# Delta rule's preparation: all products of keys with keys are issued ahead of the gate products

### What is the reference?

```python
def gdn_chunked(q, k, v, g, beta, s0, need_out):
    ...
    diff = Gc[..., :, None] - Gc[..., None, :]
    dec_strict = jnp.where(strict, jnp.exp(jnp.where(strict, diff, 0.0)), 0.0)
    a_mat = jnp.eye(CHUNK, dtype=f32) + bc[..., None] * jnp.einsum('nbhid,nbhjd->nbhij', kc, kc) * dec_strict
    ...
    sol = lax.linalg.triangular_solve(a_mat, rhs, left_side=True, lower=True, unit_diagonal=True)
    ...
    def step(s, xs):
        ...

def gdn_output(o, gate, gdn_norm_g):
    ...
    y = rms_norm(o, gdn_norm_g) * jax.nn.silu(gate.reshape(B, L, GDN_HEADS, GDN_DV))

# gate is a slice of the columns of modulate(x, norm1_g, sh1, sc1) @ w_in
```

### What was edited?

TensorE issues the key products of all 20 units first and then the 64 gate products. ScalarE correspondingly evicts gate products only after its last exponential, instead of two of them after the exponentials of units 4 and 13.

```diff
-            n = 0
+            for n in range(2 * TA):
+                keys_keys(n)
             for h in range(GH):
                 if h % 2 == 0:
                     pe.wait_ge(s_w[h // 2], 16 * 4)
@@
                     for k in range(KD):
-                        i = KD * g + k
                         ins = nc.tensor.matmul(ps[:, 6 + g % 2, :], w[:, h // 2, k, (h % 2) * P:(h % 2 + 1) * P],
                                                hT[:, k, LC + 512 * r:LC + 512 * r + 512], start=(k == 0), stop=(k == KD - 1))
-                        if n < 2 * TA and i >= (3 * n) // 2:
-                            keys_keys(n)
-                            n += 1
                     ins.then_inc(gate_mm, 1)
@@
                 ins.then_inc(dec, 1)
-                if n == 4 or n == 13:
-                    gate_out(n // 13)
-            for g in range(2, 2 * GH):
+            for g in range(2 * GH):
                 gate_out(g)
```

### Where does the old version spend its time?

The page is one execution under the profiler, slowest core; times in us unless marked ns, Lnnn a source line. Parts: engine busy times, 40 slices in busy tenths (PEclk is TensorE's granted clock), DMA queues, the critical chain, the costliest instruction groups (busy, mean ns, idle before and its releaser), DMA issues. The chain is left out here.

```text
span 3519.0 us, 38439 instructions
## 1 busy us (share of the span) xinstructions
PE 3257.9 (93%) x14240; PEld 1864.4 (53%) x14240; DVE 2241.1 (64%) x3666; ACT 905.9 (26%) x1793; POOL 842.3 (24%) x700
## 2 busy tenths in 40 slices
PE   7998999977996599999988999999899799999999
PEld 2446765546853233333334564355444688887443
DVE  4727844766465666666648778899476877776510
ACT  3006733433521111111113233233411222221000
POOL 0003410035700011010001100143330566664000
PEclk9999999988997799999999999999999899999999
DMA  7400000034343588888854032212312112221600
GB/s 265 172 0 25 1 14 24 25 110 113 97 156 158 186 337 347 338 348 338 322 194 149 30 71 93 66 63 73 134 41 103 60 67 72 72 72 69 254 24 36
DMA packets 204827, 450.59 MB, mean 128 GB/s; under 512 B 73449, under 2 KB 111497, under 8 KB 191953
## 3 DMA queue, kind: packets, MB, share of 16 engines
q1 hardware_dynamic: 195218, 416.67, 33.0%
q0 software_dynamic: 8272, 29.38, 2.8%
q10 hardware_dynamic: 1152, 2.10, 0.2%
HBM read 392.03 MB, written 54.89 MB: 127 GB/s over the span
## 5 line engine op out<-in xcount | busy, mean ns | idle before, releaser
L3976 PE MATMUL psum<-arena 128*128 128x256 f32 x2156 | 479.7, 384 | 20.4 <-ACT arena L4063 15.3
L3976 PEld LDWEIGHTS psum<-arena 128*128 128x128 f32 x2156 | 412.7, 192 | 87.4 <-ACT arena L4063 22.5
L2045 PE MATMUL psum<-arena 128*64 128x512 f32 x896 | 395.6, 599 | 1.1 <-ACT arena L2126 1.1
L2046 PE MATMUL psum<-arena 128*64 128x512 f32 x896 | 395.6, 599 | 0.0
L2045 PEld LDWEIGHTS psum<-arena 128*64 128x64 f32 x896 | 120.7, 138 | 247.1 <-issue 242.1
L4301 PE MATMUL psum<-arena 128*128 128x512 f32 x512 | 221.8, 595 | 7.8 <-DMA arena<-hid_scratch 7.8
L2075 PE MATMUL psum<-arena 128*128 128x512 f32 x512 | 227.5, 601 | 1.1 <-ACT arena L2163 1.1
L771 PE MATMUL psum<-arena 128*128 128x512 f32 (+1 forms) x512 | 198.3, 540 | 1.1 <-PEq L486 1.1
L3327 POOL TENSOR_SCALAR arena<-arena 128x128 f32<-128x128 f32 (+7 forms) x64 | 112.9, 1776 | 339.6 <-DVE arena L3363 339.6
L3237 PE MATMUL psum<-arena 128*128 128x512 f32 x400 | 183.8, 602 | 3.5 <-ACT arena L3299 3.2
L500 POOL TENSOR_TENSOR arena<-arena 128x1280 f32<-128x1280 f32 x32 | 93.0, 2906 | 369.5 <-DVE arena L618 369.5
(11 more groups left out here) (620 smaller groups left out, 5933.6 us busy)
## 6 DMA issues: line engine op xcount, KB each, us to landing
arena<-in_w_gate_dram SPq DMA_DIRECT2D x32, 2048.0 KB, 9.5
arena<-in_w_up_dram SPq DMA_DIRECT2D x32, 2048.0 KB, 15.0
arena<-in_w_down_dram SPq DMA_DIRECT2D x32, 2048.0 KB, 13.2
arena<-in_w_mod_dram SPq DMA_DIRECT2D x11, 2048.0 KB, 8.1
arena<-gd_rows SPq DMA_DIRECT2D x56, 256.0 KB, 4.1
hid_scratch<-arena SPq DMA_DIRECT2D x21, 512.0 KB, 2.8
arena<-in_w_in_dram SPq DMA_DIRECT2D x5, 2048.0 KB, 18.5
arena<-in_w_ffn_gate_dram SPq DMA_DIRECT2D x5, 2048.0 KB, 8.6
```

The costliest lines, as they stand in the source:

```text
L2045: nc.tensor.matmul(ps[lo, bank, :], left[:, k], right["gate"][:, k], start=first and k == 0, stop=last and k == 3, skip_group_check=not first)
L2046: ins = nc.tensor.matmul(ps[hi, bank, :], left[:, k], right["up"][:, k], start=first and k == 0, stop=last and k == 3, skip_group_check=no ...
L3976: ins = nc.tensor.matmul(out, l[:, k], r[:, k], start=first and k == 0, stop=k == 1, skip_group_check=not first)
```

### How long did it take before?

| | |
|---|---|
| median of 3 runs | 3516.66 us (3514.31 to 3522.12) |
| span of the profiled execution | 3519.0 us |
| TensorE matmul busy over the span | 3257.9 us (93%) |
| VectorE busy over the span | 2241.1 us (64%) |
| 740 to 750 us: PE, DVE, POOL busy; granted clock | 10.00, 3.84, 6.25 us; 1.00 |
| 790 to 800 us: PE, DVE, POOL busy; granted clock | 10.00, 9.13, 0.00 us; 1.00 |
| 820 to 830 us: PE, DVE, POOL busy; granted clock | 5.99, 9.52, 9.21 us; 0.64 |
| waits, 700 to 830 us: VectorE's product (L1426) for key products | 6.7 us in 6 waits |
| waits, 700 to 830 us: the same for ScalarE's exponential | 19.0 us in 7 waits |

### What was expected?

The prediction took the row-buffer ring to pace the key phase and the gate products' end to delay the recurrence: +25 us moved behind, -7 us gained, so +18 us, 3535 us, range 3527 to 3541 us.

### Did it help?

New time over old: 1.0068, so slower.

The changed kernel takes 3542.89 us (median of 4 runs, 3539.05 to 3548.33); the kernel before took 3517.51 us in the same runs (3514.31 to 3522.12). The ratio is 1.0068, 95% interval 1.0053 to 1.0082, so it is slower by 18.6 to 28.8 us, 24 us in the middle (25.4 us by the two medians).

What follows compares the result with a forecast made beforehand.

Steps and rivals of the forecast that it cites:

- 25 us of TensorE's work would move behind the key phase: TensorE, key phase: 58 of 128 gate instructions, 25 us, now done there at almost no cost, go behind it.
- their end is on the path: Gate products end 17 to 20 us later, near 828 us; VectorE waits for it before zeroing states, then computes inverse columns.
- nothing behind the stage gives the delay back: Recurrence and after: it starts later by the whole delay, and nothing behind it has a reserve to return it.
- the key phase gives 5 to 8 us back: Key phase: ScalarE's two evictions and VectorE's 6.7 us of waits for TensorE go, gaining 5 to 8 us.
- The sum: Whole kernel: +25 us of moved gate products less 7 us gained gives +18 us, or 3535 us.
- the ring of row buffers: Key phase: four row buffers pace the units, one turn about 7.4 us for four units, 1.85 us a unit.
- near its pace: Key phase: the ring already runs near its own pace, so only 5 to 8 us are taken as gain.
- The way to the other side: Rival: ring alone near 1.27 us a unit, key phase ends some 15 us earlier, 3515 us; faster by over 0.2%: 0.03.

### Why was the prediction right in its direction and wrong in its size?

The main cause of the slower time: TensorE had 29 of the 64 gate products done in the gaps between the key products, since the key products of a unit must wait for a PSUM bank that VectorE frees after row load, mask and exponential. With all key products ahead, TensorE stands idle in those gaps (27.9 us idle in front of key products instead of 3.1 us, 9.7 us of the new sum being the stage's start), and all 64 gate products stand behind them. They end 23.2 us later, counted from the stage's start. VectorE's zeroing of the states waits for that end, and the recurrence over the chunks for both: its first update comes 23.1 us later. The program got 24 us slower by the ratio of the runs (18.6 to 28.8 us), and 3542.89 against 3517.51 us by the medians.

**That 25 us of TensorE's work would move behind the key phase (the stretch of the 20 units' key products): right.** Of the 128 gate instructions 58, of 0.43 us each, had been done before the last key unit. After the change the stretch from the last key unit to the last gate product is 56.2 us instead of 30.2 us, 26.0 us more. The 1.0 us above the sum lies in the first gate products, which began at the lower clock: the first 25 instructions take 12.04 us, 0.48 us each, and the granted clock from 775 to 780 us is 0.50, the 1.2 GHz level, after a stretch in which TensorE was busy for 0.43 of 5 us (770 to 775 us). With 16 of the 64 gate products put back between the first key units, and nothing else, the zeroing of the states came 12.4 us earlier and the kernel took 3534.5 us, some 10 us less by the ratios.

**That their end is on the path, with VectorE's later columns behind it: right.** VectorE's wait for the gate products grew from 3.7 to 16.9 us, and 24.6 us pass from there to the recurrence's first update, as before (24.7 us). With the 20 columns of block inverses that stood behind the wait done ahead of it, the changed kernel took 3531.52 us: some 11 us of the loss came back without touching TensorE's order. In the kernel before, the same edit gave 3516.19 us, 3.8 us less than the 3519.96 us beside it; there the wait to fill was only 3.7 us. What stays between the two is 15.3 us by the medians and 13.1 us in the traces at the recurrence's first update, where VectorE now waits 7.0 us for TensorE: that is what the later end costs through TensorE itself.

**That nothing behind the stage gives the delay back: right.** In the two traces the recurrence's first update is 24.2 us later and its last 24.6 us later; 1.0 us of both is an earlier start of the whole stage in the kernel before.

**That the key phase gives 5 to 8 us back: wrong, and this is the step that failed.** From the stage's start to the last key unit on TensorE it got 2.8 us shorter, and from VectorE's first product to its last 2.2 us (43.7 against 45.9 us). The sum should have read +26.0 - 2.8 = +23.2 us, where it read +25 - 7 = +18 us. The prediction had priced the gain by the 6.7 us that VectorE spent waiting for key products. They shrank to 3.4 us, but a wait that is taken away shortens a chain only as far as no other ends next, and two others did. The first is GpSimd's (POOL) wait in front of unit 12's mask (start us, us, work [idle before <-releaser]):

```profile
760.32 1.26 POOL L1152 TENSOR_TENSOR arena<-arena 128x512 f32<-128x512 f32 x1 [6.33 <-DMA arena<-gd_rows]
...
759.34 1.26 POOL L1152 TENSOR_TENSOR arena<-arena 128x512 f32<-128x512 f32 x1 [6.38 <-DMA arena<-gd_rows]
```

The first row is the kernel before, the second the changed one. By unit 11 VectorE's products had gained 4.1 us. At unit 12 GpSimd waits 6.4 us for its rows in both kernels, as their load stands in SyncE's queue behind eight block stores, which wait for VectorE's transposes of units 0 to 7; those ended only 2.4 us earlier, and 2.0 us of the gain were left. With the stores issued behind two more row loads, that wait fell to 2.3 us, another of 3.9 us came two units later, and the kernel took 3542.89 us, no less. With row loads 12 to 16 taken out of that queue, unit 14 was reached 4.1 us sooner, and all of it was lost by unit 15: VectorE waited 2.1 us for the first group's blocks, and four of its column operations took 2.65 us longer beside GpSimd's masks. That kernel took 3544.81 us. The second limit is VectorE itself. From unit 15's product to the last it works without a pause, 12.3 us before and 12.1 to 12.3 us in the three kernels with the new order, so that no row and no key product that comes earlier shortens this stretch. The trace of before showed both limits.

The pace that the prediction gave the ring of row buffers, 1.85 us a unit, was read off the first turn alone. The kernel before took 2.4 us a unit over all 20 (45.9 us for 19 steps). At 1.85 us the phase would have lost 10.8 us, so the "near its pace" on which the 5 to 8 us rested did not follow from that figure. Of the rest of the miss, 1.0 us is the gate products' start at the lower clock, and 0.9 us is the base, which was 3517.51 us in the comparison instead of 3516.66 us; what is left lies within the spread of the runs.

**The way to the other side, a ring at GpSimd's 1.27 us a unit, did not occur:** 19 steps took 43.7 us from product to product, 2.3 us each. At 1.27 us they would have taken 24.1 us, 21.8 us less than before, more than the 15 us that the prediction put there.

### What carries over to other kernels?

When independent work sits in the gaps of a chain paced by buffers, count what it fills: its duration is added wherever its end is waited for, here 26.0 us for 29 gate products, and 0.78 us came back for each one returned to a gap. Only the little that the chain itself was waiting for it is gained. To price that gain, follow the chain past the wait that goes to the one that ends next, and look for stretches in which an engine works without a pause: what arrives earlier there gains nothing. Here 3.3 of 6.7 us of waits went, and the chain got 2.2 us shorter. Work that needs nothing of a late producer belongs ahead of the wait for it on its engine: here it was worth some 11 us with the long wait and 4 us with the short one.

### What did the runs show of the hardware?

VectorE's column operations of 128x30 to 128x84 took 0.2 to 0.3 us with GpSimd idle, and up to 1.2 us with a mask of GpSimd beside them. In the run with ScalarE's row loads:

```profile
765.18 0.20 DVE L1410 TENSOR_TENSOR arena<-arena 128x30 f32<-128x30 f32 x1
765.22 3.71 POOL L1153 TENSOR_TENSOR arena<-arena 128x512 f32<-128x512 f32 x3 [2.14 <-DMA arena<-gd_rows]
765.42 1.14 DVE L1411 TENSOR_TENSOR arena<-arena 128x30 f32<-128x30 f32 x1
766.59 1.19 DVE L1410 TENSOR_TENSOR arena<-arena 128x58 f32<-128x58 f32 x1
767.82 1.22 DVE L1411 TENSOR_TENSOR arena<-arena 128x58 f32<-128x58 f32 x1
```

Three masks run from 765.22 to 768.93 us, 1.24 us each if they share it evenly, and the three column operations beside them end at 766.56, 767.78 and 769.04 us, each about 0.1 us behind the end of a mask. The first, at 765.18 us, took 0.20 us. The Trainium skill, "SBUF — State Buffer", section "SBUF: two separate sides", says that a VectorE operation with two SBUF inputs and a GpSimd operation that reads SBUF lock each other out for the whole instruction; the trace agrees, with a 0.2 us operation stretched to 1.2 us by a 1.24 us mask.

The granted clock was lower where the gaps stood empty. From 728 to 780 us it is 0.73 on average after the change, with TensorE busy for 31.8 of 52 us, and 0.90 before, with 48.0 of 52 us busy. A key product's instruction took 366 ns on average instead of 295 ns. Most of that seems to have fallen into time in which TensorE waited anyway: it still stood idle for 18.0 us in front of key products, and VectorE's waits for them fell from 6.7 to 3.4 us. No run kept the clock high with the gaps empty, so this stays an argument.
